# Hybrid attention, mLSTM and PEER step on one core: the bias line stored in eight pieces, u and the query weights loaded over 128 partitions, row additions respaced

## The chip, the cores and the metric

One core of a Trainium2 chip. The metric is the device time of one execution in microseconds, as the median of several executions. The kernel runs all of the reference in one launch.

## The reference

512 prompt frames and 32 sample frames of width 1024 go through one layer. Cut to what matters here:

```python
z = rmsnorm(x, g1) @ w_in + b_in           # aq ak av | mq mk mv | mo | gates | ga gb
att = softmax(q k^T / 8 + rel_bias[clip(d)]) v     # band of 9 chunks of 64, 8 heads
h = mlstm(mq, mk, mv, ig, lf)              # 4 heads, 128 x 128 state
x = x + (sigmoid(ga) * (att @ w_att) + sigmoid(gb) * (sigmoid(mo) * h @ w_ml)) @ w_out
# PEER: 8 heads, product keys 128 x 128, 16 of 16384 experts per head and frame
xn = rmsnorm(x, g2)
q = xn @ wq                                # 1024 x 1024
fv, eidx = top16(top16(q0 keys0) + top16(q1 keys1))
act = gelu(peer_u[eidx] . xn)              # peer_u, peer_v: 16384 x 1024 float32
x = x + sum(softmax(fv) * act * peer_v[eidx])
y = rmsnorm(x, g_final)
```

## The kernel before

The program is a row of blocks, each with a hand-written instruction stream per engine: `project` (input projection, mLSTM, attention), `merge`, `queries`, `search`, `experts`, `finish`. A block ends when all its engines have ended. Float32 products are made of three products of halves (high x high, high x low, low x high), so each weight tile is first split: a cast (`*_high`) and a subtraction (`*_low`).

**project.** SP loads w_in in tiles of 128 columns (`load_tile`, L393), 128 partitions x 8 rows x 512 B, into two slots of `w_raw`. POOL splits tile i (`split`, L464: L470 cast, L472 subtraction); tile i + 2 is loaded once tile i is split (L395). PE works through `units`: two per tile (L363) for mq (tiles 0 to 3) and mk (4 to 7), five per pair of tiles for mv (8 to 11), then the four gate products; aq, ak and av (tiles 12 to 23) follow, beside the mLSTM. ACT or DVE takes each unit out (mk: DVE L647, mv: L643). `line` is the relative bias of all distances, 768 numbers for each of 8 heads, on 8 partitions. It is written to DRAM once for each of 128 rows (`line_dram`, 8 x 128 x 768, tensor rel_line) and read back skewed as `bias` (L433), after the mLSTM. The store is one transfer, behind tile 5 on SP's queue:

```python
for i in range(2, EARLY + 4):
    load_tile(i)
    if i == 5:
        sp.wait_ge(line_done, 1)
        sp.dma_start(k.line_dram, bcast(line, 1, P)).then_inc(line_stored, 16)
```

SP waits for it before the bias loads (L430), and DVE before the mLSTM's loop, which reuses `line`'s space (L705).

**queries.** SP loads small constants, the sub keys, norm2_g over all partitions (L1357), the query weights `w[c]`, c = 0 and 1 for the halves of 512 columns (L1360), and the first three tiles of peer_u, then copies the scaled frames (`gathered.x`). The rows of wq and the columns of u are permuted: partition 32a + j holds rows 256a + 32b + j of wq, as eight blocks b, so that a transpose of 32 x 32 blocks on DVE gives u's transpose. Each load takes one a, 32 partitions. ACT casts wq tile m (L1383, m = 0 and 1 between its casts of x, L203), POOL subtracts, PE multiplies.

**search.** 128 steps n, one for each tile of 128 rows of peer_u. SP, per step: `hidden.load` of u tile n + 3 into one of three slots (four transfers of 128 KB, L1284), the store of `gelu_out` n - 1 (224 KB, L1323), and 28 times a store of 1 MB of routing. DVE transposes tile n + 2 (L1291) and makes uT_low (L1303), ACT makes uT_high and the gelu, PE the products of 448 frames (L1311). In between DVE sorts, POOL and ACT make one-hot matrices for the routing on PE (L1597), all at steps that class `Plan` fixes from a table of costs. 96 frames' worth of rows are handled apart (`Gathered`): POOL fetches 96 times 128 rows of 4 KB of peer_u by indirect transfers (L1229) into a ring of three, DVE multiplies them (L1239).

**experts.** 128 steps n: v tile n is loaded (512 KB), split by ACT (L1834) and DVE (L1859), the weighted hidden units are split (L1861), PE multiplies (L1888). Beside it POOL fetches 96 x 128 rows of peer_v, and DVE adds each to `gathered_acc` (`Gathered.add`, L1258 and L1261), in steps n >= 8 that 5 does not divide. `finish` adds up and writes y.

Of the kernel before, what the change touches and what calls it, by code (L numbers as in the profile page):

```python
# [14 lines left out]
P = 128  # L15
# [17 lines left out]
QUARTERS, BLK = 4, 32  # L33
FETCHED = P // 2
SETS = P // FETCHED
HALVED = P - FETCHED
N = 3 * P + HALVED
# [12 lines left out]
PICKS = HELD * TOPK  # L50
LATE = 2
AHEAD_LOADS = 64 if HALVED else 48
MORE = PH * TOPK // SETS
ALL = PICKS + MORE
LOADS = QUARTERS + 2
# [35 lines left out]
def program(nc, x_prompt, x_sample, cache_att_k, cache_att_v, state_mlstm_C, state_mlstm_n, state_mlstm_m,  # L91
# [4 lines left out]
    with ExitStack() as whole:  # L96
# [12 lines left out]
        k.ones = keep("ones", [P, P])  # L109
        k.same = keep("same_frame", [P, TS + FETCHED])  # L110
        k.x = keep("x", [P, NT, D])
# [23 lines left out]
        area = [keep(f"area{i}", [P, n * D]) for i, n in enumerate((4, 5, 4))]  # L135
        k.area0, k.area2 = area[0][:, :], area[2][:, :]
        k.v_nat = k.area2.rearrange("p (v d) -> p v d", v=4)
# [18 lines left out]
        with ExitStack() as last:  # L156
            hold = holder(last)
            gathered.acc = hold("gathered_acc", [P, 2, D])
# [58 lines left out]
def project(nc, k, hold, x_prompt, x_sample, cache_att_k, cache_att_v, state_mlstm_C, state_mlstm_n,  # L217
# [165 lines left out]
    with nc.Block() as block:  # L383
        @block.sync
        def _(sp):
# [26 lines left out]
            for i in range(2, EARLY + 4):  # L412
                load_tile(i)
                if i == 5:


                    sp.wait_ge(line_done, 1)
                    sp.dma_start(k.line_dram, bcast(line, 1, P)).then_inc(line_stored, 16)
            sp.wait_ge(*side_evicted(len(side) - 1))
# [9 lines left out]
            sp.wait_ge(m_stored, 32)  # L429
            sp.wait_ge(line_stored, 16)  # L430
            for h in range(AH):
# [187 lines left out]
        def _(dve):  # L619
# [84 lines left out]

            dve.wait_ge(line_stored, 16)  # L705
            for h in range(MH):
# [499 lines left out]
class Gathered:  # L1206
# [3 lines left out]
    def __init__(self, nc, k, keep, peer_u, peer_v):  # L1210
        self.nc, self.k, self.peer_u, self.peer_v = nc, k, peer_u, peer_v
        self.rows = keep("gathered_rows", [P, RING, D])
        self.x = keep("gathered_x", [P, 2, D])
        self.index = keep("gathered_index", [P, ALL], U32)
        self.weight = keep("gathered_weight", [P, ALL])
        self.pre = keep("gathered_pre", [P, ALL])
        self.acc = None
        self.fetched = [k.sem(f"row_fetched{i}") for i in range(RING)]
        self.x_ready, self.index_ready, self.more_ready = (k.sem(n) for n in ("gathered_x_ready", "gathered_index_ready", "gathered_more_ready"))
        self.weight_ready, self.used, self.pre_gelu = (k.sem(n) for n in ("gathered_weight_ready", "row_used", "gathered_gelu"))  # L1220

    def fetch(self, pool, m):

        pool.wait_ge(self.index_ready, 1)
        if m % ALL >= PICKS:
            pool.wait_ge(self.more_ready, 32 * SETS)
        after(pool, self.used, m - RING + 1)
        table = self.peer_u if m < ALL else self.peer_v
        self.nc.gpsimd.indirect_dma_start(self.rows[:, m % RING, :], None, table[0],  # L1229
                                          bass.IndirectOffsetOnAxis(ap=self.index[:, m % ALL:m % ALL + 1], axis=0)  # L1230
                                          ).then_inc(self.fetched[m % RING], 16)

    def arrived(self, eng, m):
        eng.wait_ge(self.fetched[m % RING], 16 * (m // RING + 1))

    def dot(self, dve, m):
        self.arrived(dve, m)
        row = self.rows[:, m % RING, :]
        self.nc.vector.scalar_tensor_tensor(out=row, in0=row, scalar=1.0, in1=self.x[:, 0 if m < PICKS else 1, :], op0=ALU.mult, op1=ALU.mult,  # L1239
                                            accum_out=self.pre[:, m:m + 1]).then_inc(self.used, 1)  # L1240
# [5 lines left out]
    def weigh(self, dve):  # L1246
        dve.wait_ge(self.weight_ready, 1)
        dve.wait_ge(self.more_ready, 32 * SETS)
        dve.wait_ge(self.pre_gelu, 1)
        self.nc.vector.tensor_tensor(self.weight[:, :], self.weight[:, :], self.pre[:, :], ALU.mult).then_inc(self.weight_ready, 1)  # L1250

    def add(self, dve, m):
        self.arrived(dve, ALL + m)
        dve.wait_ge(self.weight_ready, 2)
        row, w = self.rows[:, (ALL + m) % RING, :], self.weight[:, m:m + 1]
        acc = self.acc[:, 0 if m < PICKS else 1, :]
        if m in (0, PICKS):
# [7 lines left out]
class Hidden:  # L1265
# [60 lines left out]
def queries(nc, k, hold, hidden, gathered, norm2_g, peer_wq, peer_sub_keys):  # L1326
# [16 lines left out]
    with nc.Block() as block:  # L1343
# [8 lines left out]
        def _(sp):  # L1352
# [13 lines left out]
            for g in range(1, EXTRA):  # L1366
                sp.dma_start(gathered.x[g * TS:(g + 1) * TS, 0, :], gathered.x[0:TS, 0, :]).then_inc(gathered.x_ready, 16)
            sp.wait_ge(row_scaled, 2)
            for g in range(SETS - 1):
                sp.dma_start(gathered.x[g * FETCHED:(g + 1) * FETCHED, 1, :], gathered.x[HALVED:P, 1, :]).then_inc(gathered.x_ready, 16)  # L1370
            sp.wait_ge(gathered.x_ready, 16 * (EXTRA - 1 + SETS - 1))

        @block.scalar
        def _(act):
# [3 lines left out]
            def split_weights(m):  # L1378
                if m % 4 == 0:
                    act.wait_ge(wq_loaded[m // 4], 16 * QUARTERS)  # L1380
                if m >= 2:
# [50 lines left out]
        def _(dve):  # L1432
# [5 lines left out]
            for u in range(2 * NT):  # L1438
# [3 lines left out]
                                           op0=ALU.mult, op1=ALU.mult).then_inc(row_scaled, 1)  # L1442
            nc.vector.scalar_tensor_tensor(out=gathered.x[HALVED:P, 1, :], in0=x[HALVED:P, 3, :], scalar=k.rstd[HALVED:P, 3:4], in1=g2_row[HALVED:P, :],
                                           op0=ALU.mult, op1=ALU.mult).then_inc(row_scaled, 1)
            nc.vector.tensor_reduce(k.same[:, 0:TS], ident[:, :].rearrange("p (g t) -> p t g", g=EXTRA), AX.X, ALU.add)
            nc.vector.tensor_reduce(k.same[:, TS:], ident[:, :].rearrange("p (g t) -> p t g", g=SETS), AX.X, ALU.add)
            for n in range(2):
# [4 lines left out]
def search(nc, k, hold, hidden, gathered, peer_v):  # L1452
# [53 lines left out]
    with nc.Block() as block:  # L1506
        @block.sync
        def _(sp):
            def step(n):
# [4 lines left out]
                if n == plan.repack:  # L1514
                    sp.wait_ge(pick_done, 1)
                    for g in range(SETS):
                        half, picks = slice(g * FETCHED, (g + 1) * FETCHED), slice(g * MORE, (g + 1) * MORE)
                        sp.dma_start(gathered.index[half, PICKS:], flat[HALVED:P, picks]).then_inc(gathered.more_ready, 16)
                        sp.dma_start(gathered.weight[half, PICKS:], picked[HALVED:P, 2, picks]).then_inc(gathered.more_ready, 16)
                for b in plan.routing.get(n - 3, []):  # L1520
# [145 lines left out]
        def _(dve):  # L1666
# [25 lines left out]
            def sort(q):  # L1692
# [38 lines left out]
                if q == 2:  # L1731
                    dve.wait_ge(gathered.more_ready, 32 * SETS)
                nc.vector.tensor_tensor(w3, fv[:, 0:H], fv[:, 0:H, 0:1].broadcast_to([P, H, TOPK]), ALU.subtract).then_inc(gap_done, 1)
# [58 lines left out]
def experts(nc, k, hold, gathered, peer_v):  # L1792
# [15 lines left out]
    with nc.Block() as block:  # L1808
# [40 lines left out]
        def _(dve):  # L1849
# [46 lines left out]
def finish(nc, k, hold, gathered, final_g, y_prompt, y_sample):  # L1896
# [7 lines left out]
    with nc.Block() as block:  # L1904
# [10 lines left out]
        def _(pe):  # L1915
            for t in range(4):
# [3 lines left out]
                if t == 3:  # L1920
                    for c in range(2):
                        ins = nc.tensor.matmul(ps[HALVED:P, 2 * t + c, :], same[:, TS:], gathered.acc[:, 1, c * 512:(c + 1) * 512], start=True, stop=True)  # L1922
                ins.then_inc(turned, 1)
# [48 lines left out]
```

## Time and profile before

| | us |
|---|---|
| median of 3 runs | 2185.53 |
| lowest, highest | 2179.06, 2189.41 |
| the profiled execution | 2187.16 |
| its span, first to last instruction | 2185.4 |
| PE busy | 2011.7 (92%) |
| DVE busy | 1282.9 (59%) |
| ACT busy | 918.6 (42%) |
| POOL busy | 797.6 (36%) |
| DMA, SP's queue | 318.98 MB, 50.4% of 16 engines |
| DMA, POOL's queue | 100.68 MB, 15.0% of 16 engines |
| mean granted TensorE clock | 0.961 |

The profile is of one execution. A busy share says how much of the span an engine worked; PE is TensorE's matmuls, PEld its weight loads. DMA shares are means over the core's 16 DMA engines: 0.5 is either eight of them all the time or all of them half of it. SPq is SP's queue of DMA issues; the time beside an issue is that of issuing it. The clock is a share of 2.4 GHz. The stages lie at about 0 to 550 us (project), to 663 (merge), to 748 (queries), to 1515 (search), to 2166 (experts), to the end (finish).

### The profile page before, as it was taken

How to read it: one execution, taken by the hardware profiler on the slowest of the kernel's cores; microseconds unless marked ns; L12 is line 12 of the kernel's file. 1: busy time of each engine (PE TensorE's matmuls, PEld its weight loads, DVE VectorE, ACT ScalarE, POOL GpSimd, SP SyncE). 2: the span in 40 equal slices, each digit the busy share in tenths (PEclk: the TensorE clock that was granted, in tenths of full speed). 3: DMA queues.
4: the chain of work that ended last, by engine and by line, in shares of the span. 5: the costliest groups of instructions: out<-in, count | busy, mean ns of one | idle time of the engine just before them, and what ended most of it. 6: DMA issues, size and time to landing. Idle time of an engine off the chain costs nothing. (4 is left out here: it accounts for less than half of the span.)

```text
span 2185.4 us, 32122 instructions
## 1 busy us (share of the span) xinstructions
PE 2011.7 (92%) x11629; PEld 1826.0 (84%) x11629; DVE 1282.9 (59%) x2482; ACT 918.6 (42%) x2008; POOL 797.6 (36%) x780
## 2 busy tenths in 40 slices
PE   7299987998996999999999999996999999999997
PEld 6298876886895998898999999996989889998896
DVE  2014352334613299999999855552566666666666
ACT  4012112224314233585888888882333323323333
POOL 4142322322321201485898888880011111111110
PEclk9699988999997999999999999998999999999999
DMA  6431135222606166788889899988679879889873
GB/s 150 71 87 39 39 127 91 81 77 89 210 20 137 41 178 184 203 256 239 254 233 264 247 265 265 259 255 271 221 253 293 284 252 298 284 273 298 269 252 108
DMA packets 304465, 421.70 MB, mean 193 GB/s; under 512 B 32116, under 2 KB 248692, under 8 KB 300724
## 3 DMA queue, kind: packets, MB, share of 16 engines
q1 hardware_dynamic: 276660, 318.98, 50.4%
q0 software_dynamic: 27648, 100.68, 15.0%
q8 instruction: 93, 1.52, 0.3%
q14 instruction: 64, 0.52, 0.1%
HBM read 346.43 MB, written 72.42 MB: 192 GB/s over the span
## 5 line engine op out<-in xcount | busy, mean ns | idle before, releaser
L1311 PE MATMUL ps<-x_high,uT_high 128*128 128x448 f32 x1024 | 383.9, 375 | 15.8 <-DVE uT_low L1303 15.8
L1888 PE MATMUL ps<-hid_high,v_high 128*128 128x448 f32 x1024 | 376.9, 368 | 22.8 <-DVE hid_low L1861 22.8
L1555 POOL TENSOR_SCALAR area<-iota_row,chosen 128x128 f32<-128x128 f32 x448 | 376.5, 854 | 2.6
L1888 PE MATMUL ps<-hid_low,v_high 128*128 128x448 f32 x1024 | 375.7, 367 | 0.0
L1888 PE MATMUL ps<-hid_high,v_low 128*128 128x448 f32 x1024 | 375.7, 367 | 0.0
L1311 PE MATMUL ps<-x_high,uT_low 128*128 128x448 f32 x1024 | 375.3, 367 | 0.0
L1311 PE MATMUL ps<-x_low,uT_high 128*128 128x448 f32 x1024 | 374.9, 366 | 0.0
L1834 ACT CAST v_high<-area 128x1024 fp32r<-128x1024 f32 x128 | 134.2, 1048 | 448.2 <-PE ps L1888 369.7
L1229 POOL DMA_INDIRECT gathered_rows<-in_peer_v_dram,gathered_index x96 | 96.8, 1009 | 570.1 <-DVE gathered_acc L1261 481.5
L1859 DVE TENSOR_TENSOR v_low<-area,v_high 128x1024 fp32r<-128x1024 f32 x128 | 156.8, 1225 | 233.7 <-ACT v_high L1834 233.7
L1303 DVE TENSOR_TENSOR uT_low<-u_turned,uT_high 128x1024 fp32r<-128x1024 f32 x128 | 159.3, 1244 | 158.8 <-ACT uT_high L1298 158.8
L1888 PEld LDWEIGHTS ps<-hid_high,v_high 128*128 128x128 f32 x1024 | 192.6, 188 | 44.0 <-DVE v_low L1859 25.8
L1311 PEld LDWEIGHTS ps<-x_high,uT_high 128*128 128x128 f32 x1024 | 194.0, 189 | 34.5 <-DVE uT_low L1303 20.0
L363 PE MATMUL ps<-xnT_high,w_high 128*128 128x272 f32 x576 | 176.3, 306 | 42.1 <-POOL w_low L472 41.0
L1888 PEld LDWEIGHTS ps<-hid_low,v_high 128*128 128x128 f32 x1024 | 192.7, 188 | 17.1
L1888 PEld LDWEIGHTS ps<-hid_high,v_low 128*128 128x128 f32 x1024 | 192.6, 188 | 17.2
L1311 PEld LDWEIGHTS ps<-x_high,uT_low 128*128 128x128 f32 x1024 | 193.4, 189 | 14.8
L1311 PEld LDWEIGHTS ps<-x_low,uT_high 128*128 128x128 f32 x1024 | 194.1, 190 | 13.7
L1229 POOL DMA_INDIRECT gathered_rows<-in_peer_u_dram,gathered_index x96 | 108.2, 1128 | 251.3 <-DVE gathered_rows L1239 176.0
L1291 DVE STREAM_TRANSPOSE u_turned<-u_nat 128x1024 uint32<-128x1024 uint32 x128 | 158.7, 1240 | 29.0 <-DMA u_nat<-in_peer_u_dram 27.8
L363 PE MATMUL ps<-xnT_high,w_low 128*128 128x272 f32 x576 | 169.1, 294 | 0.0
L363 PE MATMUL ps<-xnT_low,w_high 128*128 128x272 f32 x576 | 168.9, 293 | 0.0
(289 smaller groups left out, 3731.5 us busy)
## 6 DMA issues: line engine op xcount, KB each, us to landing
u_nat<-in_peer_u_dram SPq DMA_DIRECT2D x512, 128.0 KB, 4.7
area<-in_peer_v_dram SPq DMA_DIRECT2D x128, 512.0 KB, 5.3
hidden<-gelu_out SPq DMA_DIRECT2D x128, 224.0 KB, 3.3
routing<-dense SPq DMA_DIRECT2D x28, 1024.0 KB, 6.1
w_raw<-in_w_in_dram SPq DMA_DIRECT2D x44, 512.0 KB, 4.0
area<-hidden SPq DMA_DIRECT2D x8, 1792.0 KB, 8.6
gelu_in<-hidden SPq DMA_DIRECT2D x8, 1792.0 KB, 9.5
routing_in<-routing SPq DMA_DIRECT2D x8, 1792.0 KB, 16.7
```

The costliest lines, as they stand in the source:

```text
L363: ins = nc.tensor.matmul(pe_out, a(kk), b(kk), start=(kk == 0 and p == 0), stop=(kk == KD - 1 and p == 2))
L1229: self.nc.gpsimd.indirect_dma_start(self.rows[:, m % RING, :], None, table[0], bass.IndirectOffsetOnAxis(ap=self.index[:, m % ALL:m % ALL ...
L1291: self.nc.vector.transpose(self.u_turned[:, n % 2, :, :].bitcast(U32).rearrange("p b (g i) -> p g b i", i=BLK), self.u_nat[:, n % USLOTS, ...
L1303: self.nc.vector.tensor_tensor(self.low[:, n % 2], self.u_turned[:, n % 2], self.high[:, n % 2], ALU.subtract).then_inc(self.low_done, 1)
L1311: ins = self.nc.tensor.matmul(self.k.ps[:, b, 0:N], w[:, b, kk, :], x[:, kk, 0:N], start=(kk == 0 and p == 0), stop=(kk == KD - 1 and p == 2))
L1555: ins = nc.gpsimd.tensor_scalar(first[:, b % AREAS, f, :], iota[:, :], chosen[:, 0, c:c + 1], None, ALU.is_equal)
L1834: nc.scalar.copy(v_high[:, n % 2, :], v_nat[:, n % V, :]).then_inc(v_high_done, 1)
L1859: nc.vector.tensor_tensor(v_low[:, n % 2, :], v_nat[:, n % V, :], v_high[:, n % 2, :], ALU.subtract).then_inc(v_low_done, 1)
L1888: ins = nc.tensor.matmul(ps[:, kk, 0:N], v[:, b, kk * P:(kk + 1) * P], h[:, b, :], start=(n == 0 and p == 0), stop=(n == P - 1 and p == 2))
```

## The change

The store of `line` becomes eight transfers of 16 of the 128 rows, one behind each of tiles 5 to 12; the two waits for it ask for all eight. Each load of a u tile takes 32 rows of peer_u and spreads them over all 128 partitions (partition 32a + i gets quarter a of row i), in place of one quarter of all 128 rows on 32 partitions. The query weights come as one block b for all partitions, eight transfers a half in place of four. `gathered.add` is called by a line that reaches 96 at step 120, in place of four steps of five. The constants for the rows fetched apart become tables for several sets of frames, with one set filled in, the same 64 frames as before. `posf` and `picked` lie in `area1` behind qT, no longer in buffers of their own.

```diff
+PIECES = 8
@@ project, SP
-                if i == 5:
+                if 5 <= i < 5 + PIECES:
                     sp.wait_ge(line_done, 1)
-                    sp.dma_start(k.line_dram, bcast(line, 1, P)).then_inc(line_stored, 16)
+                    rows = slice((i - 5) * P // PIECES, (i - 4) * P // PIECES)
+                    sp.dma_start(k.line_dram[:, rows], bcast(line, 1, P // PIECES)).then_inc(line_stored, 16)
...
-            sp.wait_ge(line_stored, 16)
+            sp.wait_ge(line_stored, 16 * PIECES)
@@ project, DVE
-            dve.wait_ge(line_stored, 16)
+            dve.wait_ge(line_stored, 16 * PIECES)
@@ Hidden.load
-        for a in range(QUARTERS):
-            sp.dma_start(self.u_nat[a * BLK:(a + 1) * BLK, v, :].rearrange("i (g d) -> i g d", g=P // BLK),
-                         self.peer_u[0, n * P:(n + 1) * P, a * D // QUARTERS:(a + 1) * D // QUARTERS].rearrange("(g i) d -> i g d", i=BLK)
+        for g in range(QUARTERS):
+            rows = n * P + g * BLK
+            sp.dma_start(self.u_nat[:, v, g * 256:(g + 1) * 256], self.peer_u[0, rows:rows + BLK, :].rearrange("i (a d) -> a i d", a=QUARTERS)
                          ).then_inc(self.u_loaded[v], 16)
@@ queries, SP
             for c in range(2):
-                for a in range(QUARTERS):
-                    sp.dma_start(w[c][a * BLK:(a + 1) * BLK, :, :],
-                                 peer_wq[0, a * D // QUARTERS:(a + 1) * D // QUARTERS, c * 512:(c + 1) * 512].rearrange("(b j) n -> j b n", j=BLK)
+                for b in range(KD):
+                    sp.dma_start(w[c][:, b, :], peer_wq[0].rearrange("(a b j) n -> a b j n", a=QUARTERS, j=BLK)[:, b, :, c * 512:(c + 1) * 512]
                                  ).then_inc(wq_loaded[c], 16)
@@ search
-    posf = hold("posf", [P, 3, PH, TOPK])
-    picked = hold("picked", [P, 3, P])
+    beyond = k.area1[:, PH * T:PH * T + 6 * P].rearrange("p (w a n) -> p w a n", w=2, a=3)
+    posf, picked = beyond[:, 0].rearrange("p a (h n) -> p a h n", h=PH), beyond[:, 1]
@@ experts, DVE
-                if n >= 8 and n % 5 != 0 and (n - 8) * 4 // 5 < ALL:
+                while added[0] < min(ALL, (n - 6) * ALL / (P - 14)):
                     gathered.add(dve, added[0])
                     added[0] += 1
```

SP's queue in `project` before, from tile 2 on; behind a name stands the shape of the target:

```order
L399 DMA w_raw<-in_w_in_dram 128x8x128 x4
L418 DMA rel_line<-work 1024x1x768
L399 DMA w_raw<-in_w_in_dram 128x8x128 x22
L420 DMA out_dram<-x 128x4x512
L421 DMA out_dram<-x 32x512
```

and now:

```order
L402 DMA w_raw<-in_w_in_dram 128x8x128 x4
L420 DMA rel_line<-work 8x16x768
L402 DMA w_raw<-in_w_in_dram 128x8x128
L420 DMA rel_line<-work 8x16x768
L402 DMA w_raw<-in_w_in_dram 128x8x128
...
L420 DMA rel_line<-work 8x16x768
L402 DMA w_raw<-in_w_in_dram 128x8x128 x15
L422 DMA out_dram<-x 128x4x512
```

Tile 6 stood behind the whole store; now it stands behind the first eighth, and each of the next seven tiles behind one more.

SP's queue in `queries` and at the start of `search` before:

```order
L1357 DMA g_row<-in_norm_g_dram 128x1024
L1360 DMA area<-in_peer_wq_dram 32x8x512 x8
L1284 DMA u_nat<-in_peer_u_dram 32x4x256 x12
L1367 DMA gathered_x<-gathered_x 32x1024 x3
L1370 DMA gathered_x<-gathered_x 64x1024
...
L1284 DMA u_nat<-in_peer_u_dram 32x4x256 x8
L1323 DMA hidden<-gelu_out 128x448
```

and now:

```order
L1364 DMA g_row<-in_norm_g_dram 128x1024
L1367 DMA area<-in_peer_wq_dram 128x1x512 x16
L1292 DMA u_nat<-in_peer_u_dram 128x1x256 x12
L1373 DMA gathered_x<-gathered_x 32x1024 x3
L1380 DMA gathered_x<-gathered_x 64x1024
...
L1292 DMA u_nat<-in_peer_u_dram 128x1x256 x8
L1330 DMA hidden<-gelu_out 128x448
```

The order is the same; the query weights have 16 transfers for 8, and the shapes differ. The sources' shapes are not in these rows: they were 32 x 8 x 512 and 32 x 4 x 256, and are now 4 x 32 x 512 and 4 x 32 x 256, by the diff.

## Rows read from the trace of the kernel before

**Rows 1.** The page: busy shares, and busy tenths in 40 slices.
```profile
PE 2011.7 (92%) x11629; PEld 1826.0 (84%) x11629; DVE 1282.9 (59%) x2482; ACT 918.6 (42%) x2008; POOL 797.6 (36%) x780
...
PE   7299987998996999999999999996999999999997
...
DMA  6431135222606166788889899988679879889873
```
**Rows 2.** Waits in 40 to 130 us: who waited for whom, us in total, times, longest.
```profile
POOL w_high L470 <- DMA w_raw<-in_w_in_dram: 55.0, 2, 54.5
...
PE ps L363 <- POOL w_low L472: 41.0, 1, 41.0
```
**Rows 3.** Timeline of SP's queue and POOL: start, duration, instruction, idle before.
```profile
36.03 0.82 SPq L418 DMA_DIRECT2D rel_line<-work  x1
43.31 48.61 SPq L399 DMA_DIRECT2D w_raw<-in_w_in_dram  x2
...
101.22 1.04 POOL L470 CAST w_high<-w_raw 128x1024 fp32r<-128x1024 f32 x1 [54.50 <-DMA w_raw<-in_w_in_dram]
102.34 2.34 POOL L472 TENSOR_TENSOR w_low<-w_raw,w_high 128x1024 fp32r<-128x1024 f32 x1
```
**Rows 4.** DMA in 36 to 97 us: packets, MB, share; issues with us to landing.
```profile
q1 hardware_dynamic: 3072, 4.10, 51.8%
...
w_raw<-in_w_in_dram SPq DMA_DIRECT2D x2, 512.0 KB, 49.7
```
**Rows 5.** Windows: stretch, length, busy us by engine, clock, DMA share, GB/s.
```profile
64.00:68.00 4.00, 0.00 (x0) 0.00 (x0) 0.32 (x1) 0.00 (x0) 0.00 (x0) 1.00 0.51 59
68.00:72.00 4.00, 0.00 (x0) 0.00 (x0) 0.00 (x0) 0.00 (x0) 0.00 (x0) 0.55 0.47 51
...
104.00:109.00 5.00, 4.18 (x18) 4.21 (x19) 0.00 (x0) 0.00 (x0) 4.41 (x4) 0.50 0.38 105
```
**Rows 6.** Timeline of ACT in the queries stage.
```profile
684.70 1.04 ACT L1383 CAST wq_high<-area 128x1024 fp32r<-128x1024 f32 x1 [6.89 <-DMA area<-in_peer_wq_dram]
...
715.27 1.05 ACT L1383 CAST wq_high<-area 128x1024 fp32r<-128x1024 f32 x1 [2.70 <-PE ps L1427]
```
**Rows 7.** Windows: in the queries stage, and the search stage.
```profile
672.00:696.00 24.00, 8.97 (x40) 7.08 (x40) 12.00 (x43) 12.74 (x44) 4.70 (x2) 0.57 1.07 210
...
748.00:1491.00 743.00, 726.76 (x4068) 673.71 (x4068) 602.73 (x1367) 524.54 (x1289) 486.72 (x546) 1.00 0.84 238
```
**Rows 8.** DMA in 108 to 120 us, tiles of w_in alone.
```profile
q1 hardware_dynamic: 3126, 1.58, 48.1%
```
**Rows 9.** Timeline of DVE: a key unit and a value unit.
```profile
63.82 0.50 DVE L647 TENSOR_SCALAR mkT<-ps,b_col 128x272 f32<-128x272 f32 x1 [2.50 <-PE ps L363]
...
124.90 0.42 DVE L643 TENSOR_TENSOR mv_nat<-ps,b_mv 128x256 f32<-128x256 f32 x1 [2.43 <-PE ps L363]
```
**Rows 10.** DMA in 760 to 780 us: u, and stores of gelu_out.
```profile
q1 hardware_dynamic: 2569, 2.63, 51.1%
```
**Rows 11.** DMA in 560 to 600 us: w_out and gates; GB/s by slice.
```profile
GB/s 349 350 352 370 385 387 135 17 0 241 355 369 397 244 8 16 109 189 222 37 0 0 0 67 371 378 234 0 0 0 0 0 0 0 16 0 0 49 319 367
...
q1 hardware_dynamic: 5233, 6.28, 47.5%
```
**Rows 12.** DMA in 748 to 1490 us, the search stage; q0 is POOL's queue.
```profile
DMA packets 111785, 176.61 MB, mean 238 GB/s; under 512 B 12252, under 2 KB 95808, under 8 KB 108352
...
q1 hardware_dynamic: 97600, 124.36, 58.5%
q0 software_dynamic: 14112, 51.39, 24.7%
```
**Rows 13.** DMA in 672 to 696 us: query weights and the first u tiles.
```profile
q1 hardware_dynamic: 3222, 5.05, 107.3%
```
**Rows 14.** Timeline of DVE in the experts stage: an addition, the next v_low.
```profile
2134.71 1.28 DVE L1261 SCALAR_TENSOR_TENSOR gathered_acc<-gathered_rows,gathered_weight,gathered_acc 128x1024 f32<-128x1024 f32 x1
...
2137.89 1.23 DVE L1859 TENSOR_TENSOR v_low<-area,v_high 128x1024 fp32r<-128x1024 f32 x1 [1.36 <-ACT v_high L1834]
```
**Rows 15.** Groups of PE by line in 744 to 1500 us.
```profile
L1311 PE MATMUL ps<-x_high,uT_high 128*128 128x448 f32 x1007 | 377.8, 375 | 15.8 <-DVE uT_low L1303 15.8
```

More of the change, by code:

```diff
@@ L33 @@
 QUARTERS, BLK = 4, 32
-FETCHED = P // 2
-SETS = P // FETCHED
-HALVED = P - FETCHED
+MORE = [(P - 64, 64)]
+HALVED = min(lo for lo, _ in MORE)
 N = 3 * P + HALVED
@@ L51 @@
 LATE = 2
+PIECES = 8
 AHEAD_LOADS = 64 if HALVED else 48
-MORE = PH * TOPK // SETS
-ALL = PICKS + MORE
+SETS = [P // f for _, f in MORE]
+TAKEN = [PH * TOPK // n for n in SETS]
+FROM = [PICKS + sum(TAKEN[:j]) for j in range(len(MORE) + 1)]
+ALL = FROM[-1]
+COPIES = 2 * sum(SETS)
 LOADS = QUARTERS + 2
@@ L109, in program @@
         k.ones = keep("ones", [P, P])
-        k.same = keep("same_frame", [P, TS + FETCHED])
+        k.same = keep("same_frame", [P, TS + P - HALVED])
         k.x = keep("x", [P, NT, D])
@@ L135, in program @@
         area = [keep(f"area{i}", [P, n * D]) for i, n in enumerate((4, 5, 4))]
-        k.area0, k.area2 = area[0][:, :], area[2][:, :]
+        k.area0, k.area1, k.area2 = (a[:, :] for a in area)
         k.v_nat = k.area2.rearrange("p (v d) -> p v d", v=4)
@@ L157, in program @@
             hold = holder(last)
-            gathered.acc = hold("gathered_acc", [P, 2, D])
+            gathered.acc = hold("gathered_acc", [P, 1 + len(MORE), D])
             k.acc = hold("acc", [P, KD, N])
@@ L1212, in __init__ @@
         self.rows = keep("gathered_rows", [P, RING, D])
-        self.x = keep("gathered_x", [P, 2, D])
+        self.x = keep("gathered_x", [P, 1 + len(MORE), D])
         self.index = keep("gathered_index", [P, ALL], U32)
@@ L1225, in fetch @@
         if m % ALL >= PICKS:
-            pool.wait_ge(self.more_ready, 32 * SETS)
+            pool.wait_ge(self.more_ready, 16 * COPIES)
         after(pool, self.used, m - RING + 1)
@@ L1231, in fetch, with part @@
                                           ).then_inc(self.fetched[m % RING], 16)
+    @staticmethod
+    def part(m):
+        return sum(m >= f for f in FROM[:-1])
     def arrived(self, eng, m):
@@ L1238, in dot @@
         row = self.rows[:, m % RING, :]
-        self.nc.vector.scalar_tensor_tensor(out=row, in0=row, scalar=1.0, in1=self.x[:, 0 if m < PICKS else 1, :], op0=ALU.mult, op1=ALU.mult,
+        self.nc.vector.scalar_tensor_tensor(out=row, in0=row, scalar=1.0, in1=self.x[:, self.part(m), :], op0=ALU.mult, op1=ALU.mult,
                                             accum_out=self.pre[:, m:m + 1]).then_inc(self.used, 1)
@@ L1247, in weigh @@
         dve.wait_ge(self.weight_ready, 1)
-        dve.wait_ge(self.more_ready, 32 * SETS)
+        dve.wait_ge(self.more_ready, 16 * COPIES)
         dve.wait_ge(self.pre_gelu, 1)
@@ L1255, in add @@
         row, w = self.rows[:, (ALL + m) % RING, :], self.weight[:, m:m + 1]
-        acc = self.acc[:, 0 if m < PICKS else 1, :]
-        if m in (0, PICKS):
+        acc = self.acc[:, self.part(m), :]
+        if m == 0 or m in FROM:
             ins = self.nc.vector.tensor_scalar(acc, row, w, None, ALU.mult)
@@ L1367, in _ @@
                 sp.dma_start(gathered.x[g * TS:(g + 1) * TS, 0, :], gathered.x[0:TS, 0, :]).then_inc(gathered.x_ready, 16)
[L1368 to L1371, printed above, removed]
+            sp.wait_ge(row_scaled, 1 + len(MORE))
+            copies = EXTRA - 1
+            for j, (lo, frames) in enumerate(MORE):
+                for g in range(SETS[j]):
+                    if g * frames != lo:
+                        copies += 1
+                        sp.dma_start(gathered.x[g * frames:(g + 1) * frames, 1 + j, :], gathered.x[lo:lo + frames, 1 + j, :]).then_inc(gathered.x_ready, 16)
+            sp.wait_ge(gathered.x_ready, 16 * copies)
         @block.scalar
@@ L1379, in split_weights @@
                 if m % 4 == 0:
-                    act.wait_ge(wq_loaded[m // 4], 16 * QUARTERS)
+                    act.wait_ge(wq_loaded[m // 4], 16 * KD)
                 if m >= 2:
@@ L1442, in _ @@
                                            op0=ALU.mult, op1=ALU.mult).then_inc(row_scaled, 1)
-            nc.vector.scalar_tensor_tensor(out=gathered.x[HALVED:P, 1, :], in0=x[HALVED:P, 3, :], scalar=k.rstd[HALVED:P, 3:4], in1=g2_row[HALVED:P, :],
-                                           op0=ALU.mult, op1=ALU.mult).then_inc(row_scaled, 1)
+            for j, (lo, frames) in enumerate(MORE):
+                rows = slice(lo, lo + frames)
+                nc.vector.scalar_tensor_tensor(out=gathered.x[rows, 1 + j, :], in0=x[rows, 3, :], scalar=k.rstd[rows, 3:4], in1=g2_row[rows, :],
+                                               op0=ALU.mult, op1=ALU.mult).then_inc(row_scaled, 1)
             nc.vector.tensor_reduce(k.same[:, 0:TS], ident[:, :].rearrange("p (g t) -> p t g", g=EXTRA), AX.X, ALU.add)
-            nc.vector.tensor_reduce(k.same[:, TS:], ident[:, :].rearrange("p (g t) -> p t g", g=SETS), AX.X, ALU.add)
+            for j, (lo, frames) in enumerate(MORE):
+                cols = slice(TS + lo - HALVED, TS + lo - HALVED + frames)
+                nc.vector.tensor_reduce(k.same[:, cols], ident[:, :].rearrange("p (g t) -> p t g", g=SETS[j]), AX.X, ALU.add)
             for n in range(2):
@@ L1515, in step @@
                     sp.wait_ge(pick_done, 1)
[L1516 to L1519, printed above, removed]
+                    for j, (lo, frames) in enumerate(MORE):
+                        rows, mine = slice(lo, lo + frames), slice(FROM[j], FROM[j + 1])
+                        for g in range(SETS[j]):
+                            to, picks = slice(g * frames, (g + 1) * frames), slice(g * TAKEN[j], (g + 1) * TAKEN[j])
+                            sp.dma_start(gathered.index[to, mine], flat[rows, picks]).then_inc(gathered.more_ready, 16)
+                            sp.dma_start(gathered.weight[to, mine], picked[rows, 2, picks]).then_inc(gathered.more_ready, 16)
                 for b in plan.routing.get(n - 3, []):
@@ L1731, in sort @@
                 if q == 2:
-                    dve.wait_ge(gathered.more_ready, 32 * SETS)
+                    dve.wait_ge(gathered.more_ready, 16 * COPIES)
                 nc.vector.tensor_tensor(w3, fv[:, 0:H], fv[:, 0:H, 0:1].broadcast_to([P, H, TOPK]), ALU.subtract).then_inc(gap_done, 1)
@@ L1920, in _ @@
                 if t == 3:
-                    for c in range(2):
-                        ins = nc.tensor.matmul(ps[HALVED:P, 2 * t + c, :], same[:, TS:], gathered.acc[:, 1, c * 512:(c + 1) * 512], start=True, stop=True)
+                    for j, (lo, frames) in enumerate(MORE):
+                        cols = slice(TS + lo - HALVED, TS + lo - HALVED + frames)
+                        for c in range(2):
+                            ins = nc.tensor.matmul(ps[lo:lo + frames, 2 * t + c, :], same[:, cols], gathered.acc[:, 1 + j, c * 512:(c + 1) * 512],
+                                                   start=True, stop=True)
                 ins.then_inc(turned, 1)
```

## The prediction

> **What bounds the kernel now.** I read the page's busy shares and slices first [rows 1]. TensorE is busy 2011.7 us of 2185.4, so only what changes its idle time, or its time at a low clock, moves the end. The slices show two kinds of place: early stages with holes in PE and the DMA engines mostly at half or less, and the search and expert stages, where PE stands at 9 and the DMA engines at 7 to 9 as well. The second fact is the one to keep: there the kernel is close to a second bound.
>
> The waits show the first hole: one wait of PE of 41.0 us on the split of a weight tile, and one of POOL of 54.5 us on that tile's transfer [rows 2]. The timeline says why [rows 3]: rel_line's store is issued at 36.0 us, the next two tiles (6 and 7) from 43.3 on; they land 49.7 us (median) after their issue [rows 4], and POOL begins on the first at 101.2. The windows show the DMA engines busy at 0.47 to 0.51 in the hole, at 51 to 59 GB/s [rows 5]: half of 16 engines, steadily. The store runs on eight of them. Its row in SBUF lies on 8 partitions, so its source pattern begins with a dimension of 8, while its target begins with 1024 rows.
>
> The queries stage (663 to 748 us) waits for its weights at one point: ScalarE idles 6.9 us until 684.7, when the first half is there [rows 6]. In the search stage PE is busy 726.8 us of 743 and the DMA engines 0.84 [rows 7].
>
> **The store in pieces.** Before, PE waits 41.0 us, and then works 5 us at the clock 0.50 [rows 5], which costs half of that: 43.5 in all. Now each of tiles 5 to 12 has a piece behind it, 16 rows for each of the eight engines. The price of a row: 51.8% of 16 engines over 61 us is 506 engine-us; less 2,048 tile packets at 29.5 ns (below) it is 445 for 1,024 rows, 435 ns each [rows 4]. A piece takes 7.0 us. A tile's packets are 512 B: 48.1% of 16 x 12 us over 3,126 packets is 29.5 ns [rows 8], and 64 of them per engine 1.9 us. So the eight loaded engines deliver one tile per 8.9 us, the first at 45.7. With 1 us to land and 3.4 us for POOL's cast and subtraction [rows 3], tile 7 is ready at 59, tile 9 at 77, 11 at 95, 13 at 112. PE takes 3.0 us for a unit of a key tile and 2.85 for one of the value section (a wait of DVE for PE, and DVE's own time) [rows 9]. It has tiles 4 and 5 done at 64.3 as now, 6 and 7 at 76.4, waits 0.4, has 8 and 9 done at 91, waits 3.6, has 10 and 11 done at 109, and then 12 us of gate products before it needs 13. Four us of waiting in place of 43.5: **-39 us**; bounds -27 (each tile 2 us later) and -43. The seven issues more on SP stand between waits of 3.4 us and cost nothing (one issue took 0.82 [rows 3]); without those waits they would cost 6 us. DVE's new wait, for all pieces, stands ahead of the mLSTM, behind the gate products; the last piece is there at 106, before them.
>
> **The loads of u and the query weights.** The bytes and the packets (1 and 2 KB) are what they were. What changes is the outermost dimension of each pattern. Before, both sides of each transfer began with 32. Now the SBUF side begins with 128, and the DRAM side, `i (a d) -> a i d` and `(a b j) n -> a b j n`, with 4. The one transfer in the trace whose sides differ in this way, rel_line's (1024 and 8), ran on eight engines, as many as the smaller number [rows 4, 5]. I take the same reading here: **four engines carry all of u**.
>
> The Trainium skill, "DMA: Bandwidth & Descriptors", section "Why a DMA increments its semaphore by 16 and not by 1", says that the number of engines is the largest up to 16 that divides the slowest non-unit dimension of both patterns. By that rule the store has 8 (the trace agrees, 0.47 busy) and these loads get 4; were all 16 used, this part would gain a few us instead of losing hundreds. No run so far shows it for a load whose DRAM side begins with 4.
>
> What a packet of 1 KB costs in the new layout is not known. Upper bound, as now, with 32 partitions as the target: 51.1% of 16 x 20 us over 2,569 packets, 63.6 ns [rows 10]. Nearest row with 128 partitions, w_out and the gates: 47.5% of 16 x 40 us over 5,233 packets, 58.1 ns at 1.2 KB each [rows 11]; on the line between that and 29.5 ns at 0.5 KB, 1 KB costs 50.8 ns. I take this, since its target and size are those of the new loads. In the window of the search 125 tiles of u are loaded, 64,000 packets: 3,251 engine-us, 813 on each of four engines. The rest: both queues together are busy 58.5 + 24.7% of 16 x 742 us, 9,877 engine-us [rows 12]; less u at today's price (4,070) this leaves 5,807 over 16 engines, 363 on the four as on the others. So the four need 813 + 363 = 1,176 us where the stage takes 743: **+433 us**. Upper bound 1,018 + 363 = 1,381, +638. Lower bound: all bytes at the fastest slice shown, 397 GB/s or 24.8 per engine [rows 11]: of the 176.6 MB [rows 12] u is 65.5, so the four carry 65.5 + 111.1/4 = 93.3 MB, 940 us, +197. Three slots of u are in flight, so the four engines always have work queued, and stores and gathers only mix with it. Nothing hides the rest: PE's work per step, 5.7 us, is shorter than 9.2.
>
> Query weights: the first half is 1,024 packets of 2 KB, 256 for each of four engines. At the 20.7 GB/s per engine of the w_out row (6.28 MB in 304 engine-us [rows 11]) one takes 99 ns, together 25.3 us; today the half takes 10 us (2.1 MB at the 210 GB/s of [rows 7]). **+15 us** on ScalarE's cast, behind which its x_high work is queued, and so on PE. The second half is there 25 us later, at 725, before the cast of m = 4 (at 715.3 now [rows 6], then 730). Bounds: +11 at 24.8 GB/s, and +45 at today's 12.3 per engine (5.05 MB in 412 engine-us [rows 13]), where the second half is late too. SP's eight further issues hide behind the fuller queues.
>
> **The rest.** The additions: 96 of 1.28 us, in 5 of 6 steps in place of 4 of 5, and done seven steps before the end. DVE's next v_low waits 1.4 us for ScalarE's v_high even after an addition [rows 14]: 0, bounds 0 and -2 (without that wait, 1.3 us for each addition that comes late). The picks' new place and the tables for one set add no instruction: 0.
>
> **The sum.** The profiled execution took 2187.2 us (span 2185.4), 1.6 over the median of 2185.5. 2187.2 - 39 + 15 + 433 = 2596, called **2600 us**. With the bounds: 2187.2 - 43 + 11 + 197 - 2 = 2350, and 2187.2 - 27 + 45 + 638 = 2843.
>
> **The rivals.** (1) Four engines, and packets as dear as today: 2187 - 39 + 45 + 638 = 2831. For it: 63.6 ns is measured for u itself. Against: both dear rows (63.6 ns, 12.3 GB/s per engine) are of 32-partition targets.
> (2) Four engines, and TensorE stays at its low level of 1.2 GHz. The clock was 0.55 in the second 4 us of idling [rows 5] and 0.57 over a stretch in which PE worked 9 us of 24 [rows 7]; in the search each step would now idle 3.5 us. At 0.50 the 726.8 us of work take 1,454: +711, and 2187 - 39 + 15 + 711 = 2874. Against: 5 us of work brought the clock back in the first hole, and a step has more.
> (3) The other side, **faster**: the number of engines goes by the SBUF side alone. rel_line's 8 was its SBUF side, so the trace doesn't tell this from my reading, and u's 128 would get all 16. Then -39 stands, the first half of the weights comes up to 6 us earlier (331 GB/s), and of PE's 15.8 us of waits for uT_low in the search [rows 15] some 5 go: 2187 - 39 - 6 - 5 = 2137; between 2105 and 2155. The point that decides: with 9 engines 3,251/9 + 363 are 724 us, just under today's 743; with 8 they are 769 and eat most of the gain of the pieces.
> (4) The pieces hold the tiles as long as the whole did, and all else is equal: about 2187.
>
> **How the numbers follow.** Forecast 0.60, (1) 0.17, (2) 0.06, (3) 0.15, (4) 0.02. The range 2400 to 2880 holds the first three but for their edges, 0.81; it leaves out the last 50 us of the lower bound, (3) and (4). A measurement of this kernel can tell 0.5%, 11 us, from no change: faster 0.15, same 0.01, slower 0.84.
>
> **What would show it.** Right: in the search DMA busy at 0.5 to 0.6 instead of 0.84, DVE's transposes waiting for u_nat in nearly every step, 9 us per step; the first hole gone, PE waiting under 10 us between 40 and 125 us; wq_high's first cast at about 700 us. Wrong: a DMA share near 0.8 and a search of 740 us mean 16 engines, (3); a granted clock near 0.5 in the search means (2); tile 6 cast only at 100 us means (4).

## The result and the profile after

| | before | changed |
|---|---|---|
| median, us | 2184.11 | 2423.11 |
| lowest to highest | 2179.06 to 2189.41 | 2415.25 to 2428.03 |
| profiled execution, its span | 2187.16, 2185.4 | 2420.28, 2418.5 |

The changed kernel takes 1.109 times as long (95% interval 1.105 to 1.113), 239 us more. The forecast was 2600, with a range of 2400 to 2880: slower as said, by a bit more than half of the forecast loss, and 23 us inside the lower edge of the range.

The page of the changed kernel, busy shares and tenths in 40 slices, as [rows 1] have them of before:

```profile
PE 2090.9 (86%) x11629; PEld 1882.2 (78%) x11629; DVE 1280.3 (53%) x2482; ACT 926.0 (38%) x2008; POOL 739.5 (31%) x780
...
PE   7999799989598878778887787878599999999997
...
PEclk9999899989699989989999899899799999999999
DMA  7512522260223455555555555555678888888962
```

The hole of slice 2 is gone. In the search (slices 13 to 28; before, 15 to 28) PE stands at 7 and 8 where it stood at 9, and the DMA engines mostly at 5 where they stood at 6 to 9. Less DMA activity and more waiting together are the sign: few engines have the work.

The windows of the changed kernel, in the columns of [rows 5]: the stretch in which the first half of the query weights arrives, and the search from its first product to its last.

```profile
618.00:639.00 21.00, 3.34 (x13) 2.15 (x12) 3.88 (x13) 3.09 (x12) 0.00 (x0) 0.58 0.26 100
704.00:1736.00 1032.00, 828.49 (x4112) 747.24 (x4108) 605.21 (x1373) 536.18 (x1295) 428.51 (x547) 0.91 0.52 175
```

0.26 of 16 engines are 4.2, moving 100 GB/s; [rows 7] had 1.07 and 210 with both halves and u in the queue. The search takes 1032 us; before, its products ran from 749.4 to 1510.6 us, 761 us. In the slices of 707 to 735 us, where little but u is loaded, the plateau is flat at two tenths and 90 to 98 GB/s:

```profile
DMA  2223222265222223822222225522222225722222
GB/s 97 94 94 118 91 92 94 89 241 191 89 92 98 90 97 110 321 91 94 89 92 93 97 98 218 214 88 94 92 89 97 97 95 189 266 89 92 94 89 98
```

The peaks between, up to eight tenths, are the stores of gelu_out, which more than four engines carry. Of the longest waits in the search (704 to 1736 us), who waited for whom, these three bear on the loads:

```profile
DVE u_turned L1298 <- DMA u_nat<-in_peer_u_dram: 375.7, 106, 15.6
ACT gelu_out L1326 <- DMA hidden<-gelu_out: 266.5, 61, 16.6
...
PE ps L1318 <- DVE uT_low L1310: 203.3, 88, 13.1
```

The first line was this one before, in 748 to 1510 us; the third was 15.8 [rows 15]:

```profile
DVE u_turned L1291 <- DMA u_nat<-in_peer_u_dram: 27.3, 12, 12.3
```

The second line is new (8.2 us, once, before): the next gelu waits until an earlier store has landed. My reading, which no run tried apart, is that the store's share on the four engines stands in their queues behind the loads of u.

The first hole, in the timeline of SP's queue and of POOL, as [rows 3] have it of before:

```profile
43.05 0.37 SPq L402 DMA_DIRECT2D w_raw<-in_w_in_dram  x1
43.47 1.13 SPq L420 DMA_DIRECT2D rel_line<-work  x1
46.50 0.37 SPq L402 DMA_DIRECT2D w_raw<-in_w_in_dram  x1
46.91 5.18 SPq L420 DMA_DIRECT2D rel_line<-work  x1
...
71.16 1.04 POOL L472 CAST w_high<-w_raw 128x1024 fp32r<-128x1024 f32 x1 [3.98 <-DMA w_raw<-in_w_in_dram]
...
79.01 1.04 POOL L472 CAST w_high<-w_raw 128x1024 fp32r<-128x1024 f32 x1 [4.34 <-DMA w_raw<-in_w_in_dram]
...
86.93 1.04 POOL L472 CAST w_high<-w_raw 128x1024 fp32r<-128x1024 f32 x1 [4.41 <-DMA w_raw<-in_w_in_dram]
```

Tiles come every 7.9 us; PE's wait for POOL in this stretch is this line, in place of 41.0 us [rows 2]:

```profile
PE ps L366 <- POOL w_low L474: 0.8, 1, 0.8
```

Stage by stage, in the two profiles (ends by the first row of the next): up to the queries 663.6 us before and 609.8 now, -53.8; queries 85.8 and 94.2, +8.4; search 761.2 and 1032.4, +271.2; experts, first to last product, 642 and 649, +7; the rest is the same.

### The profile page after: what moved, and what is told of

Same layout as the page of the kernel before. It is cut to its first block and busy times, and to the rows that moved or that the text cites. A ratio compares the mean times of both kernels' runs of the same rounds, so it can differ in the third digit from the quotient of the medians.

```text
span 2418.5 us, 32137 instructions
## 1 busy us (share of the span) xinstructions
PE 2090.9 (86%) x11629; PEld 1882.2 (78%) x11629; DVE 1280.3 (53%) x2482; ACT 926.0 (38%) x2008; POOL 739.5 (31%) x780
## 5 line engine op out<-in xcount | busy, mean ns | idle before, releaser
L1318 PE MATMUL ps<-x_high,uT_high 128*128 128x448 f32 x1024 | 415.5, 406 | 203.5 <-DVE uT_low L1310 203.3
L1318 PEld LDWEIGHTS ps<-x_high,uT_high 128*128 128x128 f32 x1024 | 212.4, 207 | 242.8 <-DVE uT_low L1310 225.1
L1318 PE MATMUL ps<-x_low,uT_high 128*128 128x448 f32 x1024 | 401.1, 392 | 0.0
L1318 PE MATMUL ps<-x_high,uT_low 128*128 128x448 f32 x1024 | 400.3, 391 | 0.0
L1571 POOL TENSOR_SCALAR area<-iota_row,chosen 128x128 f32<-128x128 f32 x448 | 327.7, 750 | 2.2
L1231 POOL DMA_INDIRECT gathered_rows<-in_peer_u_dram,gathered_index x96 | 98.0, 1020 | 565.7 <-DVE gathered_rows L1246 489.9
L1326 ACT ACTIVATE gelu_out<-ps 128x448 f32<-128x448 f32 x128 | 69.6, 544 | 470.1 <-DMA hidden<-gelu_out 266.5
L1318 PEld LDWEIGHTS ps<-x_high,uT_low 128*128 128x128 f32 x1024 | 211.4, 206 | 18.8
L1318 PEld LDWEIGHTS ps<-x_low,uT_high 128*128 128x128 f32 x1024 | 212.6, 208 | 17.0
## 6 DMA issues: line engine op xcount, KB each, us to landing
u_nat<-in_peer_u_dram SPq DMA_DIRECT2D x512, 128.0 KB
```

The source lines that it names most:

```text
L1318: ins = self.nc.tensor.matmul(self.k.ps[:, b, 0:N], w[:, b, kk, :], x[:, kk, 0:N], start=(kk == 0 and p == 0), stop=(kk == KD - 1 and p == 2))
L1326: self.nc.scalar.activation(self.out[:, b, :], self.k.ps[:, b, 0:N], ACT.Gelu).then_inc(self.gelu_done, 1)
L1571: ins = nc.gpsimd.tensor_scalar(first[:, b % AREAS, f, :], iota[:, :], chosen[:, 0, c:c + 1], None, ALU.is_equal)
```

## The experiments

All times are medians; a ratio is that to the kernel before, in executions of the same chip, with its 95% interval.

**e1, the pieces alone.**

```diff
-                if i == 5:
+                if 5 <= i < 5 + PIECES:
...
```

> The kernel before with the store of rel_line in eight pieces, nothing else. My theory: the whole early gain of the changed kernel (its queries stage starts at 609.8 us where it started at 663.6) comes from the pieces, 2184 - 54 = 2130 us (2122 to 2140), queries starting at about 610. Rival, the prediction's own term: the pieces give the hole and the low clock behind it, 43 us, and the other 11 came from elsewhere: 2141 to 2147, queries at about 620.

2141.9 us, ratio 0.984 (0.980 to 0.987): -41.5. The rival, the prediction's own term, was right, and my 54 was wrong. PE's waits in 30 to 130 us are down to 2 us:

```profile
PE ps L364 <- ACT mk_nat L526: 1.0, 1, 1.0
PE ps L364 <- POOL w_low L472: 1.0, 1, 1.0
```

Where did 54 come from? From the first mask of the mLSTM to the first bias load the profile before has 131.0 us, that of the changed kernel 122.3, this one 128.0. The unedited early part of e4 and e5 has 126 too, and the others 130 to 131. So some 9 us of the 54 lie in that stretch, which differs by 5 us between profiles of kernels that are the same there. That all of the 9 is such spread is not shown: the five profiles with the pieces but without the other edits have 128.0 to 130.9, and only the changed kernel has 122.3.

**e2, u as in the change, alone.**

```diff
-        for a in range(QUARTERS):
-            sp.dma_start(self.u_nat[a * BLK:(a + 1) * BLK, v, :]...
+        for g in range(QUARTERS):
+            sp.dma_start(self.u_nat[:, v, g * 256:(g + 1) * 256], ...rearrange("i (a d) -> a i d", a=QUARTERS)
```

> The kernel before with u loaded as in the change (source 4 x 32 x 256), nothing else. My theory, four engines: the search takes 1032 us from the first product to the last where it took 761, so 2184 + 271 = 2455 (2435 to 2475), DMA share in the search 0.53. Rival: part of the search's loss comes from the other edits (the pieces, the query weights): under 2430.

2458.8 us, ratio 1.128 (1.124 to 1.132): +275, and the search is that of the changed kernel, here its window:

```profile
747.00:1778.00 1031.00, 823.35 (x4114) 741.68 (x4108) 605.79 (x1373) 536.68 (x1295) 426.11 (x547) 0.92 0.52 175
```

The loss of the search is this edit's.

**e3, the same load with a source that begins with 128 (shown against e2).**

```diff
-  ...rearrange("i (a d) -> a i d", a=QUARTERS)
+  ...rearrange("i (a d) -> (i a) d", a=QUARTERS)
...
```

> As e2, the same bytes, packets of 1 KB, number of transfers and target partitions, but the source is read in the order of its rows, so that it begins with 128 in place of 4. The rows land in other places, so the experts' hidden units are not those of the reference; no time depends on their values. Theory, the outermost source dimension sets the number of engines: all 16, search 740 to 765 us, 2160 to 2190 us in all, DMA share above 0.75. Rival, the loss comes from the targets over 128 partitions or from SP's issues (1.34 us each in place of 0.45): the search stays above 1000 us and the whole near 2455.

2179.4 us, ratio 0.998 (0.996 to 1.001). The same bytes, packets of data, transfers and target partitions, and the loss is gone. The DMA share, 0.74, is just under the 0.75 that I expected:

```profile
745.00:1503.00 758.00, 742.23 (x4139) 688.08 (x4140) 609.25 (x1374) 528.72 (x1295) 490.38 (x547) 0.99 0.74 238
```

Only the order of the source's dimensions differs. That SP's issues of u take 1.34 us (median) in the changed kernel goes with the few engines: here, with as many issues of the same size, they take 0.46.

The row says one thing more. The share of SP's queue in this window is 50.2% of 16 engines over 758 us, where before it is 58.1% over 762 (748 to 1510 us): 6,088 engine-us for 7,083. The difference over 64,000 packets of u is 15.5 ns each: a packet costs 48 ns in place of 63.6. Two things differ from before, though: the target has 128 partitions in place of 32, and the source is read row after row in place of quarters of rows. Which of them gives the 15.5 ns was not tried; the changed kernel's 44 ns, read in quarters on four engines, speaks for the target. It is a gain for the DMA engines, and worth nothing to this kernel, since PE is busy 742 us of the 758.

**e5, a source that begins with 8 (shown against e2).**

```diff
-        for g in range(QUARTERS):
-            rows = ...
+            rows = self.peer_u[...].rearrange("(w g x) (a d) -> g w (x a) d", g=QUARTERS, x=4, a=4)[g]     # 8 x 16 x 256
...
```

> As e3, but the source begins with a dimension of 8 (8 x 16 x 256). Theory, eight engines: 64,000 packets at 44.5 to 50 ns over eight engines are 356 to 400 us, and with some 360 us of other traffic the eight need 716 to 760 us, as much as PE's own 761 us: 2175 to 2215 us, some waits of DVE for u. Rival, any source that isn't in row order costs the same: near 2455.

2181.0 us, ratio 1.000 (0.998 to 1.002): eight engines just carry it. DVE waits 53 us for u in the search, twice what it did, and PE doesn't notice:

```profile
741.00:1502.00 761.00, 743.27 (x4109) 688.52 (x4108) 608.85 (x1373) 528.48 (x1295) 489.24 (x547) 0.99 0.72 237
```

**e6, sources that begin with 2.**

```diff
+        for h in range(2):
+            for g in range(QUARTERS):
+                sp.dma_start(self.u_nat[64 * h:64 * (h + 1), v, g * 256:(g + 1) * 256],
+                             self.peer_u[0, rows:rows + BLK, 512 * h:512 * (h + 1)].rearrange("i (a d) -> a i d", a=2)
...
```

> u loaded in transfers of 64 partitions whose source begins with 2 (2 x 32 x 256), eight of 64 KB for a tile. Theory, two engines: 64,000 packets at 44.5 ns over two are 1,424 us, with 300 to 360 us of other traffic on them a search of 1,720 to 1,790 us, so 3140 to 3220 us in all, and a DMA share of about 0.3 in the search. Rival, SP's issues set the pace (eight of 1.34 us and a store for a step, 12.6 us): a search of about 1,610 us, 3035.

3163.8 us (one execution), inside the 3140 to 3220 of two engines and above the 3035 of SP's issues. The slices of 1000 to 1100 us have a floor of one tenth and 45 to 50 GB/s, half of the floor with four:

```profile
DMA  1236111731113261116511128311155111311113
GB/s 45 78 110 208 54 46 46 222 130 47 47 46 126 64 214 50 48 45 148 203 49 46 46 85 236 99 47 46 45 156 193 50 46 46 126 45 51 46 46 126
```

and the window of the search:

```profile
747.00:2490.00 1743.00, 1020.38 (x4108) 904.07 (x4108) 599.75 (x1373) 544.37 (x1296) 365.55 (x547) 0.76 0.31 104
```

With sources that begin with 128, 8, 4 and 2 the search takes 758, 761, 1031 and 1743 us. The Trainium skill, "DMA: Bandwidth & Descriptors", section "Why a DMA increments its semaphore by 16 and not by 1", has the number of engines as the largest up to 16 that divides the slowest non-unit dimension of both sides. For loads whose SBUF side alone would allow 16 the traces agree, with floors of 46 GB/s for 2 and 93 for 4.

The engines can also be counted without any rate. These are the packets of the search windows of e3, e5, e2 and e6, in this order:

```profile
DMA packets 113369, 180.45 MB, mean 238 GB/s; under 512 B 12432, under 2 KB 97040, under 8 KB 109712
```
```profile
DMA packets 109368, 180.43 MB, mean 237 GB/s; under 512 B 8432, under 2 KB 93040, under 8 KB 105712
```
```profile
DMA packets 107369, 180.43 MB, mean 175 GB/s; under 512 B 6432, under 2 KB 91040, under 8 KB 103712
```
```profile
DMA packets 107372, 180.45 MB, mean 104 GB/s; under 512 B 6432, under 2 KB 91040, under 8 KB 103712
```

The kernel before has 12,432 packets under 512 B too, and the changed one 6,432. Over 500 transfers of u, 8 such packets a transfer are missing in e5 and 12 in e2. If a transfer leaves one on each of its engines, 16 in e3, this is 8 and 4 engines; in e6, with 1,000 transfers of u, the same 6,432 come out with 2 each. The eight transfers of the first half of the query weights in the changed kernel leave 32, four each (618 to 639 us). Four engines, then, don't rest on the price of a packet, nor on how a source of strided rows is read.

**e4, the query weights as in the change, alone.**

```diff
-                for a in range(QUARTERS):
-                    sp.dma_start(w[c][a * BLK:(a + 1) * BLK, :, :], ...
+                for b in range(KD):
+                    sp.dma_start(w[c][:, b, :], ...[:, b, :, c * 512:(c + 1) * 512]
...
```

> The kernel before with the query weights loaded as in the change, nothing else. Theory, four engines at 83 ns for a packet of 2 KB: the first half takes 21 us in place of 10, 2184 + 8 = 2192 (2187 to 2198), and DMA busy at 0.26 while it runs. Rival, no effect since PE's other work covers it: 2184 within 3.

2191.3 us, ratio 1.005 (1.003 to 1.006): +8.0, as expected. The queue in 665 to 685 us:

```profile
q1 hardware_dynamic: 1025, 2.09, 27.6%
```

That is 4.4 engines on the mean, 86 ns a packet.

**e7, e8: the additions.**

```diff
-                if n >= 8 and n % 5 != 0 and (n - 8) * 4 // 5 < ALL:
+                while added[0] < min(ALL, (n - 6) * ALL / (P - 14)):
```

> The pieces and the respaced additions, with u and the query weights as before. Theory: the additions cost and give nothing, so this is e1 within 3 us, about 2130, faster than both kernels. Rival: the additions give back the 7 us that the expert stage of the changed kernel is longer (650 us for 643): 2137 or more.

> The kernel before with the respaced additions alone. Theory: 2184 within 4 us, the expert stage 643 us within 3. Rival: the expert stage takes 650 us as in the changed kernel, 2191.

e7 (with the pieces) is at 2143.9, ratio 0.983 (0.980 to 0.986), which can't be told from e1's 0.984 (0.980 to 0.987). e8 (alone, 12 executions) is at 2188.9, ratio 1.003 (1.002 to 1.005), 7 us above before (4 to 11 by the interval), against my expectation. The expert stage took 649.1 and 650.3 us in their profiles, 649.4 in the changed kernel, and 637.7 to 647.0 in the seven profiles with the old spacing. I took density for the cause and tried two more spacings, and e1 again.

**e9, e10, e11.**

```diff
+                while added[0] < min(ALL, (n - 7) * ALL / (P - 8)):      # e9
+                while added[0] < min(ALL, (n - 3) * ALL / (P - 4)):      # e10
```

> Pieces, and the additions evenly spaced at the old density: 96 over 120 steps (0.80 a step, last one in step 127), where the change has 96 over 114 (0.84, last in step 120). The three profiles with the change's spacing have expert stages of 649 to 650 us, the seven without it 638 to 647. Theory: the denser fetches of rows cost the 7 us (v tiles land later), so here the stage is back at 638 to 647 and the whole at 2142 as e1. Rival: the even pattern itself costs it (fetches fall on every phase of the loads of eight steps): 649 or more.

> As e9 with 96 additions over 124 steps (0.77 a step, from step 4 on). Theory: fewer fetches a step, a stage of 635 to 645 us, up to 3 us under e9. Rival, the pattern costs: 649 or more.

> The kernel of e1 once more, beside e9 and e10 on their chip: 2142 us (2136 to 2147), expert stage 638 to 647 us, both under either theory. A stage of 649 here would mean that the spread between executions explains the 7 us.

Medians 2140.6, 2136.7 and 2139.2 us, ratios 0.981 (0.979 to 0.983), 0.979 (0.977 to 0.981) and 0.980 (0.978 to 0.982). The stage is read from the first and last start of its first product, of e1, e8, e9 and e10 in this order:

```profile
L1888 PE MATMUL ps<-hid_high,v_high x1024: 362/368/712, 1474.9 to 2119.1; 128*128 128x448 f32 x171
```
```profile
L1888 PE MATMUL ps<-hid_high,v_high x1024: 362/368/713, 1517.0 to 2167.3; 128*128 128x448 f32 x171
```
```profile
L1888 PE MATMUL ps<-hid_high,v_high x1024: 362/365/713, 1477.5 to 2126.6; 128*128 128x448 f32 x171
```
```profile
L1888 PE MATMUL ps<-hid_high,v_high x1024: 362/368/714, 1472.1 to 2114.7; 128*128 128x448 f32 x171
```

644.2, 650.3, 649.1 and 642.6 us; e11 has 644.7. Taken alone, the stage of e9 (old density, evenly spaced) speaks against density, and that of e10 against evenness. But each is one execution, and e9's is the slowest of its five: 2148.6 us where the median is 2140.6, with 5 us more than e11 already before the experts. So e9's 649.1 decides nothing, and the medians of the three kernels with pieces, 2137 to 2141, hardly differ. What stays: the change's spacing costs 0 to 7 us and gives nothing. Why is open, density included.

e10, with the pieces, u and the query weights as before, and 96 additions over 124 steps, is the fastest kernel of the study: 2136.7 us, 45 less than the kernel before on its chip, and some 286 less than the changed one, which ran on another. It is not shown to beat e11, the pieces alone.

The edits measured alone, -41.5, +275, +8 and +7, add up to +249, where the whole change has +239. The intervals of e2 and of the whole are each some 9 us wide to either side, so the 10 us can be noise. The new tables and the new place of the picks were not run apart.

## Why the prediction was right, and where its sizes were off

**What bounds the kernel.** Right: a search near two bounds, and the second one, the DMA engines, took over.

**Four engines.** Right, and the step on which all hung. It was carried over from one transfer, whose 8 could as well have been its SBUF side; e3, e5 and e6 settle what that row alone didn't. Rival (3), the faster one, is out. (Its gain of 6 us on the weights was mis-sized too: 2.1 MB at 331 GB/s take 6.3 us of the 10, so 4 at most.)

**The term of u, +433: measured +271 (e2: +275).** The mechanism was right and the size was off in both its parts. The packet was put at 50.8 ns. The plateau of about 93 GB/s over four engines is 23.3 GB/s each, 44 ns for 1 KB, and e6's 46 over two is 23, the same. That gives 64,000 x 44 / 4 = 704 us in place of 813. The loads of the search run from 703 to some 1717 us (last issue 1713), 1014 us, which leaves 310 us for all else on the four, in place of 363. Why 53 us less is open, and it is not that the other traffic got cheap. Here are the shares in 704 to 1736 us:

```profile
q1 hardware_dynamic: 93040, 127.65, 35.0%
q0 software_dynamic: 14256, 51.91, 17.0%
```

Less u at 44 ns they leave 5,770 engine-us of other traffic, 361 for each engine if it is spread evenly. In 748 to 1510 us before, 58.1% and 24.3% less u at 63.6 ns leave 5,980, or 374. The shares add up the times of packets, and with 1.07 of 16 engines [rows 7] such times can overlap; then the sum overstates what an engine needs. Whether that is the 53 us no run shows.

The nearest price stood in the trace: the bound "24.8 per engine" from the fastest slice [rows 11], where the average of that window, 20.7, is one over bursts that start and end. A load on few engines that never stops is, it seems, like the middle of a burst; e3, on all 16 engines, had 48 ns.

**Nothing hides the rest.** Right: DVE waited for u 106 times in 128 steps, and a step took 8.1 us, not 9.2. There was one wait more than foreseen: the stores don't "only mix with it"; ScalarE waits 266 us until they have landed. That the end was set by the loads all the same, the 1014 us suggest; it wasn't tried apart.

**The pieces, -39: measured -41.5.** Right, in its way too, and rival (4) is out. A tile came every 7.9 us, not 8.9, so PE waited 1 to 2 us, not 4. One side step was wrong: from the third piece on an issue takes SP 4.5 to 5.8 us, where 0.8 was read before. It cost nothing, as the next tile's wait is as long.

**The query weights, +15: measured +8.** Four engines, but 83 ns for a packet of 2 KB (26.2% of 16 x 21 us over 1,054 packets of the changed kernel, 32 of them small) and not 99: 21 us for the half. Its lower bound, +11, was still too dear, since today's 10 us for the half were too few: from the first issue to the first cast it was 17.4 us before (667.3 to 684.7) and 25.1 now (614.1 to 639.2), 8 more. The sign "at about 700 us" for that cast had left out the prediction's own -39; it came at 639.2.

```profile
q1 hardware_dynamic: 1054, 2.09, 26.2%
```

**The additions, 0: measured 0 to +7**, outside the bounds 0 and -2. I had looked only at DVE, where the additions lie in waits, and not at the fetches whose times they set.

**The rivals.** (1), packets as dear as today, fell with the plateau: the price of 63.6 ns belongs to the old loads, and e3 has 48 ns. (2), the low clock: it is granted at 0.91 in the search, and PE is busy 828 us for 743, 85 us more that lie inside the waits. In e6, where a step idles longer, it is 0.76. The mechanism exists and decides nothing here.

Of the 176 us between the sum, 2596, and the 2420 of the profiled execution, then, 162 are u (109 the packet, 53 the other traffic), 7 the query weights, 15 the early part (9 of it in the mLSTM's stretch), less 7 for the experts. The sizes did not cancel each other: nearly all of them were too dear, and it was the width of the range that held the time.

## What to carry to other kernels

Before you reorder a DMA for wider targets, write down the outermost dimension of both its sides: the smaller one can be the number of engines that work, and a load that needs most of 16 engines then becomes the bound however cheap its packets are. Look for it in the profile as a plateau of the DMA share at 4, 8 or 2 of 16 while somebody waits, and in the count of packets under 512 B for a transfer. And price a saturated queue by the flat slices of a burst, not by the mean of a window that holds its ends.

## What the hardware showed that was not expected

- A packet of 1 KB costs 63.6 ns with 32 target partitions (16 engines), about 48 with 128 and a source in row order (16 engines, e3), and 44 with 128 on four engines or 64 on two (e6): 16, 21 and 23 GB/s per engine.
- A row of 3 KB read from one SBUF partition costs 435 ns on each of eight engines, 7 GB/s per engine, less than half of any of these, in one transfer or in pieces (46.0% of 16 x 4 us over 65 packets in 40 to 44 us of the changed kernel, 453 ns). Why wasn't tried.
- An issue on SP gets longer with fewer engines: of u's transfers 0.45 us (median) before and 0.46 in e3, 0.60 with eight engines, 1.34 with four and with two; of a piece of rel_line up to 5.8, where the first took 0.49. What sets it wasn't tried.
- The packets under 512 B fall by 8 a transfer with eight engines and by 12 with four (12,432, 8,432 and 6,432 over 500 transfers).
- The stretch from the mLSTM's first mask to the bias loads takes 126 to 131 us in profiles of kernels that are unedited up to there, 128 to 131 with the pieces alone, and 122 in the changed kernel.
